# Modulated norms with one pass of ScalarE instead of two, and the opening's first products in another order

### Which function is being tuned?

```python
def rms(x):
    xf = x.astype(jnp.float32)
    return (xf * lax.rsqrt(jnp.mean(xf * xf, axis=-1, keepdims=True) + EPS)).astype(x.dtype)
def modulate(h, shift, scale):
    return h * (1 + scale) + shift
def swiglu(h, wi, wo):
    g, u = jnp.split(h @ wi, 2, axis=-1)
    return (jax.nn.silu(g) * u) @ wo
def layer(x, xc, mod_l, mod_c, pre_wi, pre_wo, post_wi, post_wo, mixer, ctx_out):
    ...
    def ffn_step(t, sh, sc, g, wi, wo):
        return t + 0.5 * g * swiglu(modulate(rms(t), sh, sc), wi, wo)
    x = ffn_step(x, sh1, sc1, g1, pre_wi, pre_wo)
    xc = ffn_step(xc, ch1, cc1, cg1, pre_wi, pre_wo)
    o_l, o_c = mixer(h_lat=modulate(rms(x), sh2, sc2), h_ctx=modulate(rms(xc), ch2, cc2), ctx_out=ctx_out)
    x = x + g2 * o_l
    x = ffn_step(x, sh3, sc3, g3, post_wi, post_wo)
    ...
```

### Which lines change?

In every modulated norm VectorE now writes x/rms times the scale into `full` in one pass, ScalarE adds the shift while it rounds into `h_hi`, and VectorE computes `full` + shift - `h_hi` into `h_lo`. ScalarE's pass over `full` is gone, and so are the semaphores of `scaled`. In the opening VectorE makes the rests of both halves in place of GpSimd; ScalarE splits the second unit behind its second chunk instead of its eighth, and VectorE subtracts for both units behind all eight latent chunks. TensorE takes, chunk by chunk, the products of `w_hi` of both units (the second unit three chunks later), then the products of both `w_lo`, and then the context tokens of both units together.

```diff
--- before.py
+++ after.py
@@ -305,7 +305,7 @@
         s.parts, s.st = PARTS if N == BOTH else (slice(0, N),), st
         n = KC * len(s.parts)
         s.takes(h_lo=n, h_hi_act=n)
-        s.takes(**(dict(h_scaled=n) if mod is None else dict(scaled_ready=n, h_modulated=n)))
+        s.takes(**(dict(h_scaled=n)))
         if after is not None:
             after.next = s
         s.h = ("h_lo", s.b["h_lo"], s)
@@ -748,11 +748,51 @@
                     pe.wait_ge(S["log_ready"], st.b["log_ready"] + p)
                 pe.matmul(pm[:, 0, tok], con("ones"), square_sum[:, tok], start=True, stop=True).then_inc(S["square_summed"], 1)
 
+            def first_opening(u, v, x, name, count):
+
+                blocks, (lat, ctx) = range(u.run.cols // P), PARTS
+
+                def by_hi(w, k):
+                    for m in blocks:
+                        o, hi = ps[w.slot][:, m, lat], weights(w_hi[w.slot], w, k, m * P, P)
+                        pe.matmul(o, hi, x[0][:, k, lat], start=k == 0, stop=False)
+                        pe.matmul(o, hi, x[1][:, k, lat], start=False, stop=False)
+
+                def by_lo(w):
+                    open_unit(w)
+                    for k in range(KC):
+                        for m in blocks:
+                            pe.matmul(ps[w.slot][:, m, lat], weights(w_lo[w.low], w, k, m * P, P), x[0][:, k, lat],
+                                      start=False, stop=k == KC - 1)
+
+                late = 3
+                pe.wait_ge(hi_ready, u.count)
+                for k in range(KC + late):
+                    if k < KC:
+                        pe.wait_ge(S[name], count + k + 1)
+                        by_hi(u, k)
+                    if k == late:
+                        pe.wait_ge(hi_ready, v.count)
+                    if k >= late:
+                        by_hi(v, k - late)
+                by_lo(u)
+                by_lo(v)
+                for k in range(KC):
+                    pe.wait_ge(S[name], count + KC + k + 1)
+                    for w in (u, v):
+                        for m in blocks:
+                            last = products(w, x, ctx, k, m)
+                        if k == KC - 1:
+                            last.then_inc(unit_done, 1)
+
             def opening(s, x):
 
                 norm = s.opens
                 name, count, _ = norm.h
                 u, v = Unit(s.run, 0), Unit(s.run, 1)
+                if norm.st is None:
+                    first_opening(u, v, x, name, count)
+                    return
                 if s.N == BOTH:
                     between = (KC - 2, norm.st, 1) if norm.st is not None else None
                     open_unit(u)
@@ -1346,21 +1386,14 @@
             def rounded(s, p, c):
 
                 tok, at_c = s.parts[p], p * KC + c
+                act.wait_ge(S["h_scaled"], s.b["h_scaled"] + at_c + 1)
+                src = full[:, c % RING, tok]
                 if s.mod is None:
-                    act.wait_ge(S["h_scaled"], s.b["h_scaled"] + at_c + 1)
-                    nc.scalar.copy(h_hi[:, c, tok], full[:, c % RING, tok]).then_inc(S["h_hi_act"], 1)
+                    nc.scalar.copy(h_hi[:, c, tok], src).then_inc(S["h_hi_act"], 1)
                     return
                 layer, which = s.mod
-                shift = mod_sb[layer][:, 3 * which * KC + c, p:p + 1]
-                scale = mod_sb[layer][:, (3 * which + 1) * KC + c, p:p + 1]
-                act.wait_ge(S["scaled_ready"], s.b["scaled_ready"] + at_c + 1)
-                nc.scalar.activation(h_hi[:, c, tok], scaled[:, c % 2, tok], ACT.Identity, bias=shift, scale=scale).then_inc(S["h_hi_act"], 1)
-                if s.after is None and p == 0:
-                    return
-                if c >= RING:
-                    act.wait_ge(S["h_lo"], s.b["h_lo"] + at_c - RING + 1)
-                nc.scalar.activation(full[:, c % RING, tok], scaled[:, c % 2, tok], ACT.Identity, bias=shift,
-                                     scale=scale).then_inc(S["h_modulated"], 1)
+                nc.scalar.activation(h_hi[:, c, tok], src, ACT.Identity,
+                                     bias=mod_sb[layer][:, 3 * which * KC + c, p:p + 1]).then_inc(S["h_hi_act"], 1)
 
             def next_table(s):
 
@@ -1376,8 +1409,8 @@
                 for p in range(len(s.parts)):
                     for c in range(KC):
                         rounded(s, p, c)
-                    if p == 0:
-                        split(Unit(*units[1]))
+                        if (p, c) == (0, 1):
+                            split(Unit(*units[1]))
                 next_table(s)
 
             def proj(s):
@@ -1931,59 +1964,47 @@
             def scale(s, p, c):
 
                 tok, at_c = s.parts[p], p * KC + c
-                if s.mod is None:
-                    if c >= RING:
-                        dve.wait_ge(S["h_lo"], s.b["h_lo"] + at_c - RING + 1)
-                    nc.vector.scalar_tensor_tensor(full[:, c % RING, tok], xs[:, c, tok], vec(s.gain, c), rstd[:, tok],
-                                                   ALU.mult, ALU.mult).then_inc(S["h_scaled"], 1)
-                    return
-                if c >= 2:
-                    dve.wait_ge(S["h_modulated"], s.b["h_modulated"] + at_c - 1)
-                    if s.after is None and not p:
-                        dve.wait_ge(S["h_hi_act"], s.b["h_hi_act"] + c - 1)
-                nc.vector.tensor_tensor(scaled[:, c % 2, tok], xs[:, c, tok], rstd[:, tok], ALU.mult).then_inc(S["scaled_ready"], 1)
+                if c >= RING:
+                    dve.wait_ge(S["h_lo"], s.b["h_lo"] + at_c - RING + 1)
+                elif s.mod is not None and not c:
+                    mods_known(s)
+                by = vec(s.gain, c) if s.mod is None else mod_sb[s.mod[0]][:, (3 * s.mod[1] + 1) * KC + c, p:p + 1]
+                nc.vector.scalar_tensor_tensor(full[:, c % RING, tok], xs[:, c, tok], by, rstd[:, tok],
+                                               ALU.mult, ALU.mult).then_inc(S["h_scaled"], 1)
+
+            def mods_known(s):
+
+                dve.wait_ge(S["mods_summed"], s.b["mods_summed"])
+                if s.b["mods_kept"]:
+                    dve.wait_ge(S["mods_kept"], s.b["mods_kept"])
+                dve.wait_ge(S["mods_ready"], s.b["mods_ready"])
 
             def remainder(s, p, c):
 
                 tok, at_c = s.parts[p], p * KC + c
                 dve.wait_ge(S["h_hi_act"], s.b["h_hi_act"] + at_c + 1)
-                if s.mod is not None:
-                    dve.wait_ge(S["h_modulated"], s.b["h_modulated"] + at_c + 1)
-                nc.vector.tensor_tensor(h_lo[:, c, tok], full[:, c % RING, tok], h_hi[:, c, tok].bitcast(F32),
-                                        ALU.subtract).then_inc(S["h_lo"], 1)
+                src, hi = full[:, c % RING, tok], h_hi[:, c, tok].bitcast(F32)
+                if s.mod is None:
+                    ins = nc.vector.tensor_tensor(h_lo[:, c, tok], src, hi, ALU.subtract)
+                else:
+                    shift = mod_sb[s.mod[0]][:, 3 * s.mod[1] * KC + c, p:p + 1]
+                    ins = nc.vector.scalar_tensor_tensor(h_lo[:, c, tok], src, shift, hi, ALU.add, ALU.subtract)
+                ins.then_inc(S["h_lo"], 1)
 
             def norm(s):
                 if s.after is not None:
                     return
                 dve.wait_ge(x_landed, 16)
                 dve.wait_ge(S["rstd_ready"], s.b["rstd_ready"])
-                for c in range(KC):
-                    scale(s, 0, c)
-                    if c == 1:
+                for p in range(len(s.parts)):
+                    for c in range(KC + 2):
+                        if c < KC:
+                            scale(s, p, c)
+                        if c >= 2:
+                            remainder(s, p, c - 2)
+                    if p == 0:
                         split(Unit(*units[0]))
-                    if c:
-                        modulated(s, c - 1)
-                modulated(s, KC - 1)
-                split(Unit(*units[1]))
-                dve.wait_ge(S["h_lo"], s.b["h_lo"] + KC)
-                for c in range(KC + 2):
-                    if c < KC:
-                        scale(s, 1, c)
-                    if c >= 2:
-                        remainder(s, 1, c - 2)
-
-            def modulated(s, c):
-
-                layer, which = s.mod
-                if c >= RING:
-                    dve.wait_ge(S["h_lo"], s.b["h_lo"] + c - RING + 1)
-                if not c:
-                    dve.wait_ge(S["mods_summed"], s.b["mods_summed"])
-                    dve.wait_ge(S["mods_ready"], s.b["mods_ready"])
-                dve.wait_ge(S["scaled_ready"], s.b["scaled_ready"] + c + 1)
-                nc.vector.tensor_scalar(full[:, c % RING, PARTS[0]], scaled[:, c % 2, PARTS[0]],
-                                        mod_sb[layer][:, (3 * which + 1) * KC + c, 0:1],
```

(12 more changed lines are left out.)

### What does the profiler show before the change?

The page is one execution under the profiler, slowest core; times in us unless marked ns, Lnnn a source line. Parts: engine busy times, 40 slices in busy tenths (PEclk is TensorE's granted clock), DMA queues, the critical chain, the costliest instruction groups (busy, mean ns, idle before and its releaser), DMA issues.

```text
span 2897.7 us, 44140 instructions
## 1 busy us (share of the span) xinstructions
PE 2816.9 (97%) x18476; PEld 2545.0 (88%) x18476; DVE 1963.7 (68%) x2815; ACT 1173.1 (40%) x1556; POOL 543.8 (19%) x416
## 2 busy tenths in 40 slices
PE   8999999989999999999999999999999999999999
PEld 7888887857888888888878999998999999999999
DVE  4767754385767857556577755887676678867665
ACT  4212244375312233222366434445544444545443
POOL 1100100000100101001000100996000129930000
PEclk9999999999999999999999999999999999999999
DMA  8556522202546545455322576553466565535664
GB/s 278 170 165 189 181 90 87 88 1 73 158 153 200 178 140 147 126 155 160 110 89 59 147 206 169 151 181 118 146 174 181 163 181 153 154 119 173 162 186 139
DMA packets 593174, 427.34 MB, mean 147 GB/s; under 512 B 16849, under 2 KB 571089, under 8 KB 592721
## 3 DMA queue, kind: packets, MB, share of 16 engines
q1 hardware_dynamic: 592976, 424.53, 49.3%
HBM read 423.43 MB, written 1.05 MB: 146 GB/s over the span
## 4 chain that ended last, share of the span: by engine, by line
PE 83%; DVE 8%; ACT 5%; issue 2%; DMA 2%; SPq 0%; ACTq 0%; DVEq 0%
PE ps L713 23%; PE ps L715 23%; PE ps L714 23%; DVE w_lo L1828 3%; ACT w_hi L1279 2%; PE ps L958 1%; PE ps L959 1%; PE ps L960 1%; PE pm L937 1%; PE ps L827 1%; PE ps L828 1%; PE ps L829 1%; DMA raw<-in_w_in 1%; DVE tap_t L2645 1%; ACT h_hi L1357 1%
## 5 line engine op out<-in xcount | busy, mean ns | idle before, releaser
L713 PE MATMUL ps<-h_hi,w_hi 128*128 128x256 f32 (+1 forms) x3456 | 1109.5, 321 | 20.4 <-DVE w_lo L1828 18.2
L714 PE MATMUL ps<-h_lo,w_hi 128*128 128x256 f32 (+1 forms) x3456 | 1100.3, 318 | 0.0
L715 PE MATMUL ps<-h_hi,w_lo 128*128 128x256 f32 (+1 forms) x3456 | 1100.0, 318 | 0.0
L1828 DVE TENSOR_TENSOR w_lo<-raw,w_hi 128x2048 fp32r<-128x2048 f32 (+2 forms) x376 | 809.1, 2153 | 311.9 <-ACT w_hi L1279 308.4
L1279 ACT CAST w_hi<-raw 128x2048 fp32r<-128x2048 f32 (+2 forms) x376 | 630.9, 1679 | 446.3 <-PE ps L715 298.7
L713 PEld LDWEIGHTS ps<-h_hi,w_hi 128*128 128x128 f32 x3456 | 664.2, 192 | 68.9 <-DVE w_lo L1828 20.5
L714 PEld LDWEIGHTS ps<-h_lo,w_hi 128*128 128x128 f32 x3456 | 664.3, 192 | 43.8 <-issue 0.2
L715 PEld LDWEIGHTS ps<-h_hi,w_lo 128*128 128x128 f32 x3456 | 664.1, 192 | 43.3
L2669 POOL TENSOR_TENSOR act_lo<-sil,act_hi 128x512 fp32r<-128x512 f32 (+1 forms) x132 | 156.5, 1186 | 1646.9 <-DVE act_hi L2093 1258.6
L713 PE MATMUL ps<-act_hi,w_hi 128*128 128x256 f32 (+1 forms) x1122 | 367.4, 327 | 0.7 <-DVE w_lo L1828 0.5
L714 PE MATMUL ps<-act_lo,w_hi 128*128 128x256 f32 (+1 forms) x1122 | 366.5, 327 | 0.0
(11 more groups left out here) (296 smaller groups left out, 3295.2 us busy)
## 6 DMA issues: line engine op xcount, KB each, us to landing
chunk_w<-in_ada_t SPq DMA_DIRECT2D x128, 512.0 KB, 3.5
raw<-in_w_in SPq DMA_DIRECT2D x62, 1024.0 KB, 5.3
raw<-in_ffn_pre_wi SPq DMA_DIRECT2D x88, 512.0 KB, 5.2
raw<-in_ffn_post_wi SPq DMA_DIRECT2D x88, 512.0 KB, 5.2
raw<-in_ffn_pre_wo SPq DMA_DIRECT2D x32, 704.0 KB, 4.6
raw<-in_ffn_post_wo SPq DMA_DIRECT2D x32, 704.0 KB, 4.6
raw<-in_w_ffn_gate SPq DMA_DIRECT2D x44, 512.0 KB, 4.0
raw<-in_w_ffn_up SPq DMA_DIRECT2D x44, 512.0 KB, 5.3
```

The source lines that it names most:

```text
L713: pe.matmul(o, hi, x_hi[:, k, tok], start=k == 0, stop=False)
L714: pe.matmul(o, hi, x_lo[:, k, tok], start=False, stop=False)
L715: return pe.matmul(o, weights(w_lo[u.low], u, k, m * P, P), x_hi[:, k, tok], start=False, stop=k == u.run.kc - 1)
L1828: nc.vector.tensor_tensor(w_lo[u.low][:, 0:n], whole[:, 0:n], w_hi[u.slot][:, 0:n].bitcast(F32), ALU.subtract).then_inc(lo_ready, 1)
```

### How long did it take before?

| | us |
|---|---|
| median of three runs | 2898.69 (2895.61 to 2901.89) |
| profiled execution, its own time | 2899.86 |
| its span | 2897.7 |
| TensorE (PE) busy | 2816.9 (97%) |
| VectorE (DVE) busy | 1963.7 (68%) |
| ScalarE (ACT) busy | 1173.1 (40%) |
| GpSimd (POOL) busy | 543.8 (19%) |
| first product with `h_hi` starts at | 43.66 |
| VectorE `scaled`, one chunk to the next, opening | 1.20 (43.70, 44.90, 46.10) |
| first product of 512 tokens starts at | 71.12 |

### Faster or slower?

New time over old: 0.9953, so close to no change.

| | us |
|---|---|
| before, median of 6 runs | 2898.48 (2895.61 to 2901.89) |
| after, median of 6 runs | 2885.01 (2882.39 to 2887.42) |
| ratio | 0.9953, 95% interval 0.9942 to 0.9963 |
| profiled execution after, its own time / its span | 2885.47 / 2883.4 |

What follows compares the result with a forecast made beforehand. TensorE, busy 97% of the span, was taken to set the time, so its few waits around the norms count. Gains of 7.4 + 2.2 + 4 = 13.6 us gave a forecast of 2885.5 us, range 2878 to 2893.

Steps and rivals of the forecast that it cites:

- The waits: Behind four later norms: TensorE's waits nearly close as ScalarE reaches the split earlier; 2, 2, 2.4 and 1, together 7.4 us.
- the forecast of 0.8 us per chunk: In the modulated norms: a chunk takes about 0.8 us in place of 0.98, with two VectorE passes about 0.43 us each.
- The half clock: Behind the norms at 418.80 and 1087.20: TensorE's lost clock is worth 4.4 us, half of it counted, 2.2 us.
- The opening: In the opening: both units' first products run behind the chunks, the context half begins earlier; 4.5 us, of which 4 counted.
- The context half: In the opening: the context half should begin at about 55 us, not 59.5.
- The way to slower: In the opening: TensorE waits chunk by chunk, half clock some 10 us longer, also elsewhere; 2906 us; chance of slower 0.03.

### Why was the prediction right, and where a step missed?

The forecast was 2885.5 us (2878 to 2893); the measured time is 2885.0. Its sum of 13.6 us was made of three terms, and the measured gain is 13.5. That the two agree within 0.1 us is luck in part: the waits gave 0.8 us less than forecast and the opening, measured alone, 1.2 more.

**Main cause.** ScalarE makes one pass of each chunk of a modulated norm instead of two, comes sooner to the split of the second unit, and TensorE waits less for that unit behind the later modulated norms. With the new passes in those norms alone and the old opening the kernel took 2889.4 us against 2898.3, which is 8.9 of the 13.5 us; with the new opening alone 2893.0, which is 5.2. In all four traces with the new passes and nothing added to them the same product starts 1.76 to 1.78 us earlier behind each of three norms and 1.26 behind the fourth, 6.6 us in all; 0.7 to 1.0 us is lost again soon after, from 1618 to 1650 us.

**The waits, predicted 7.4 us, measured 6.6.** The mechanism was right: ScalarE's second pass had held up the split. Forecast were 2, 2, 2.4 and 1 us behind the four norms, measured 1.8, 1.8, 1.8 and 1.3. ScalarE started the split of the second unit 9.1 us after 1/rms was ready before (405.45 to 414.54), and 7.3 us after (404.67 to 411.98), 1.8 us sooner where 2.2 were forecast. The step that missed is the forecast of 0.8 us per chunk, with VectorE's two passes at 0.43 us each: 1/rms times scale costs VectorE 485 ns instead of 426 and the remainder 480 instead of 419, and the timeline has a chunk each 0.92 us (before 0.98). So the waits for the second unit's rest did not nearly close; 0.98, 0.97 and 1.40 us stayed.

**Who set the pace of the chunks.** Before, ScalarE's two passes of a chunk followed one another 0.49 us apart without a wait, 0.98 us a chunk, and VectorE stood 0.22 us a chunk for the second result. After, VectorE works without a wait, 0.92 us a chunk, and ScalarE stands 0.41. So dropping the pass handed the limit to VectorE, whose passes had become dearer. With a second pass behind each rounding again, its result read by nobody, the waits grew by 1.6 us only. That doesn't speak against ScalarE's time as the cause: those passes start 0.40 us apart, ScalarE's 0.80 us a chunk stay below VectorE's 0.92, and only the pass behind the last chunk shows. That the other 5.0 us are ScalarE's time is a reading of the traces, not a run of its own. How the whole time of that kernel, 2890.8 us, splits up stays partly open.

**The half clock, predicted 2.2 us.** The forecast counted half of an estimated 4.4 us that the granted clock of 0.50 cost behind two norms. It took 5.6 us of half clock behind the first; the trace has it from 418.1 to 424.9, 6.1 us of it behind the wait, and by the starts of the same products the two stretches cost 2.7 and 1.4, 4.1 in all. What remains of the norms' 8.9 us beside the 6.6 is 2.3, or about 3 with what is lost near 1630, so the size fits, but that it is earned was not shown, and the fit may be luck. A kernel with the old passes and the same wait of 1.62 us ran at full clock behind it (granted 1.00 from 420 to 422), and in the kernel before no half clock stood behind the longest of these waits, 2.92 us at 1453.71. The kernel after was measured twice, at mean clocks of 0.9968 and 0.9954, with the same time within 0.2 us. And with the waits of before filled by products, which overran them by 2.8 us, the time rose by 3.1 (-0.3 to 5.2), so that by the medians nothing came back. The Trainium skill, "TensorE: Matmul & The Clock Gate", section "What's actually happening", says that the gate keeps its own time, independent of the kernel, so that the point of change moves between executions; the traces agree as far as half clock stands at 418, 1087 and 2340 us in one execution and at none of these in another.

**The opening, predicted 4 us, measured 5.2 (2.6 to 7.8).** This is the time with the new opening alone. The order of products did what was forecast: both units' first products run behind the chunks, and the wait of 1.40 us between the units is gone. The step that missed is the cost of ScalarE's split between the second and third chunk, taken as 0.5 us. In the first profiled execution it was a wait of 3.17 us of TensorE, as ScalarE stood 2.16 us until the unit's weights had landed at 43.06; that execution gained 1.2 us in the opening, and four others with the new order 4 to 6. The context half, forecast for 55 us, began at 58.8 in that execution. It also ran 6.8 us of its opening at half clock, so not all of the difference is the wait. With the split moved behind the fourth chunk TensorE's longest wait for a chunk was 0.24 us and the kernel took 2881.6 us (2880.9 to 2883.0), 3.4 less. How much of the 3.4 is the wait and how much a higher clock in these runs (mean 0.9975 against 0.9968) was not separated.

**The way to slower** (TensorE waiting chunk by chunk, half clock 10 us longer, 2906 us) did not come: half clock in the opening was 6.8 us in the profiled execution, 10.2 before, and none with the split behind the fourth chunk. TensorE did wait for a chunk, 3.17 us in the first profiled execution.

### What carries over to other kernels?

Read a chunked norm as a round trip between two engines: the slower one sets the pace (ScalarE with 0.98 us a chunk before, VectorE with 0.92 after), and what frees the third engine is the last chunk plus the work that stands behind it in program order. Price both engines' passes as they will be after the change; the limit may move to the other one. A pass that is put back as a test shows its cost only if it makes its engine the slower one again. Don't put an instruction that needs a DMA's landing between chunks that another engine is hungry for; place it where the landing is past in late executions too. Don't judge a part by one profiled execution: here one trace gave the opening 0.8 us, and the time of the part alone gave 5.2.

### What did the runs show of the hardware?

In the opening of before, VectorE's pass with two scalars was twice as long beside GpSimd. Its line, duration min/median/max:

```profile
L1984 DVE TENSOR_SCALAR full<-scaled,mod_sb x8: 402/822/828, 42.1 to 49.6; 128x256 f32<-128x256 f32 x8
```

The first of the eight, with GpSimd idle, took 0.41 us, and those with its subtraction at work 0.82. The Trainium skill, "SBUF — State Buffer", section "Who interferes with whom", says that such a pass and GpSimd can lock one another out of a shared port pair; the trace agrees. The new opening leaves GpSimd out, and its chunks come each 0.92 us instead of 1.20.

ScalarE's activations with one operand per partition follow one another at 0.40 us, those with two at 0.49, which is less than their durations of 0.50 and 0.59. A pass that doesn't round took 494 ns with one such operand and 587 with two.

The landing of the same weights ahead of ScalarE's split differed between executions: the split that waited for them started at 43.06 us in one and at 40.96 in another.
